# Written-out step orders for every engine, and three shared banks for the retention projections of a two-layer hybrid decoder

### What is the reference?

```python
def _mixer_layer(x, ...):
    hn = _rms_norm(x, norm_w)
    proj = jnp.einsum('btd,de->bte', hn, w_in)
    (r_q, r_k, r_v, r_g, m_q, m_k, m_v, m_o, m_g, m_i, m_f,
     s_u, s_g, a_q, a_g) = jnp.split(proj, SPLIT_IDX, axis=-1)
    ...
    ro, ret_new = _retention(rq, rk, heads(r_v, RET_HEADS), ret_s)   # chunks of 128
    ret_out = _head_norm(ro, ret_gn) * jax.nn.silu(r_g)
    mh, c_new, n_new, m_new = _mlstm(...)                            # chunks of 128
    ml_out = _head_norm(mh * jax.nn.sigmoid(m_o), ml_gn) * jax.nn.silu(m_g)
    sy, s5r_new, s5i_new = _s5(s_u, ...)
    sy = jax.nn.gelu(sy)
    s5_out = sy * jax.nn.sigmoid(sy @ s5_w_glu) * jax.nn.silu(s_g)
    xa_out = _mem_attend(a_q, mem_k, mem_v) * jax.nn.silu(a_g)
    mix = jnp.concatenate([ret_out, ml_out, s5_out, xa_out], axis=-1)
    return x + jnp.einsum('bte,ed->btd', mix, w_out), ...
```

### Which lines change?

The generated order is replaced by eight tables of steps. A step may carry the letters of the engines (P, A, V for TensorE, ScalarE, VectorE) that do it at that place; without letters all three do. `plan` takes the engine and leaves out what isn't its own. The exponential of mLSTM's input gate becomes a step of its own on ScalarE (`p_me`), behind the second query projection. The projections of retention (`p_qk`, `p_rv`, and its `p_gate`), the sample steps `rs`, the memory keys and values, and in layer 0 the S5 inputs and the late norms, rotate over banks 0, 1 and 7. The last attention product of the prompt, `xa_av` of block 3, comes behind the output projection of block 0. The mLSTM projections keep banks 0 and 1.

```diff
--- before.py
+++ after.py
@@ -227,152 +227,134 @@
...
-RS = [("s5d",), ("rs", 0), ("rs", 1), ("s5c", 0), ("memkv",), ("rs", 2), ("s5t",), ("rs", 3), ("s5c", 1), ("rs", 4), ("s5c", 2), ("rs", 5),
-      ("s5c", 3), ("s5c", 4), ("rs", 6), ("rs", 7)] + [("s5c", i) for i in range(5, 9)]
...
-def weave(main, side):
-
-    n, m, j, held = len(main), len(side), 0, False
-    for i, st in enumerate(main):
-        yield st
-        held = st[0] == "x_inter" or held and st[0] not in ("x_sqr", "x_xo")
-        while j < m and not held and j * n < (i + 1) * m:
-            yield side[j]
-            j += 1
-    yield from side[j:]
...
-def period(l, u):
-
-
-
-    def named(kind, unit, st):
-        return [(kind + st[0], l, unit // NBLK, unit % NBLK) + st[1:]] if st is not None else []
-
-    xo, mean, var, fin = ([] if u == 0 else named("x_", u - 1, st) for st in BACK[(u - 1) // NBLK])
-    if u == 2 * NBLK:
-        return xo + mean, var + fin
-    sc0, sc1, tr, av, st0, st1, inter = (named("x_", u, st) for st in (("sc", 0), ("sc", 1), ("tr",), ("av",), ("st", 0), ("st", 1), ("inter",)))
-    xs = xo + sc0 + sc1 + mean + tr + av + st0 + var + st1 + fin + inter
-    ps = projections(l, u + 1)
-    out = []
-    for k, st in enumerate(xs):
-        out += [st] + ps[k * len(ps) // len(xs):(k + 1) * len(ps) // len(xs)]
-    return out
-
-
-def projections(l, u):
-    return [("p_" + st[0], l, u // NBLK, u % NBLK) + st[1:] for st in PROJ[u // NBLK]] if u < 2 * NBLK else []
-
-
-OPEN_RS = [("s5_in", 3), ("rs", 0), ("rs", 1), ("memkv",), ("rs", 2), ("rs", 3), ("s5c", 4), ("rs", 4), ("rs", 5), ("rs", 6), ("rs", 7)] + [("s5c", i) for i in range(5, 9)]
...
-def plan():
-
-    for l in range(DEPTH):
-
-        def of(side):
-            return [(st[0], l) + st[1:] for st in side]
-
-        units = [period(l, u) for u in range(2 * NBLK + 1)]
-        if l == 0:
-            yield from opening(units)
-            yield from weave(sum(units[2:NBLK], []), of(OPEN_RS))
-        else:
-            yield "s5_in_s", l
-            yield from projections(l, 0)[2:]
-            yield "s5_in", l, NBLK - 1
-            yield from projections(l, 0)[:2]
-            yield from weave(sum(units[:NBLK], []), of(RS))
-        yield from weave(sum(units[NBLK:2 * NBLK - 1], []), of(S5))
-        yield from of(LAST)
-        yield from of(attention())
-        for b in range(NBLK if l + 1 < DEPTH else NBLK - 1):
-            for hf in range(2):
-                yield "out", l, b, hf
-                if hf == 0 and b > 0:
-                    yield "norm_b", l + 1, b - 1
-                if hf == 0 and b == 1:
-                    yield "norm_s", l + 1
-            yield "norm_a", l + 1, b
-            if b == 0:
-                yield "out_s", l
-            if b == 2 and l + 1 < DEPTH:
-                yield "prep", l + 1
-        if l + 1 < DEPTH:
-            yield "s5_in", l + 1, 0
-            yield "s5_in", l + 1, 1
-            yield "norm_b", l + 1, NBLK - 1
-            yield "s5_in", l + 1, 2
-        else:
-            yield "outh", 0, 0
-            yield "norm_b", DEPTH, 2
-            yield "outh", 0, 1
-            yield "norm_ah", 0
-            yield "outh", 1, 0
-            yield "norm_bh", 0
-            yield "outh", 1, 1
-            yield "norm_ah", 1
-            yield "norm_bh", 1
+ORDER_OPEN = (
+    ('norm_a', 0, 0), ('norm_b', 0, 0), ('p_qk', 0, 0, 0, 0), ('p_qk', 0, 0, 0, 1), ('p_gate', 0, 0, 0, 0), ('prep', 0), ('norm_a', 0, 1),
+    ('p_gate', 0, 0, 0, 1), ('p_rv', 0, 0, 0, 0), ('p_rv', 0, 0, 0, 1), ('p_rv', 0, 0, 0, 2), ('p_rv', 0, 0, 0, 3), ('norm_b', 0, 1), ('x_sc', 0, 0, 0, 0),
+    ('p_qk', 0, 0, 1, 0), ('s5d', 0), ('x_sc', 0, 0, 0, 1), ('p_qk', 0, 0, 1, 1), ('norm_a', 0, 2), ('norm_b', 0, 2), ('p_rv', 0, 0, 1, 0),
...
+ORDER_OPEN = (
+    ('norm_a', 0, 0), ('norm_b', 0, 0), ('p_qk', 0, 0, 0, 0), ('p_qk', 0, 0, 0, 1), ('p_gate', 0, 0, 0, 0), ('prep', 0), ('norm_a', 0, 1),
+    ('p_gate', 0, 0, 0, 1), ('p_rv', 0, 0, 0, 0), ('p_rv', 0, 0, 0, 1), ('p_rv', 0, 0, 0, 2), ('p_rv', 0, 0, 0, 3), ('norm_b', 0, 1), ('x_sc', 0, 0, 0, 0),
+    ('p_qk', 0, 0, 1, 0), ('s5d', 0), ('x_sc', 0, 0, 0, 1), ('p_qk', 0, 0, 1, 1), ('norm_a', 0, 2), ('norm_b', 0, 2), ('p_rv', 0, 0, 1, 0),
+    ('x_tr', 0, 0, 0), ('x_av', 0, 0, 0), ('p_rv', 0, 0, 1, 1), ('x_st', 0, 0, 0, 0), ('p_rv', 0, 0, 1, 2), ('s5_in', 0, 0), ('p_rv', 0, 0, 1, 3),
+    ('x_inter', 0, 0, 0, 'A'), ('x_st', 0, 0, 0, 1), ('p_gate', 0, 0, 1, 0), ('s5c', 0, 0), ('p_gate', 0, 0, 1, 1), ('x_inter', 0, 0, 0, 'P'),
...
+ORDER_MLSTM0 = (
+    ('s5k', 0), ('p_mf', 0, 1, 1), ('x_sc', 0, 1, 0, 0), ('p_mq', 0, 1, 1, 0), ('s5_samp', 0), ('p_mi', 0, 1, 1), ('x_sc', 0, 1, 0, 1), ('x_tr', 0, 1, 0),
+    ('p_mq', 0, 1, 1, 1), ('x_av', 0, 1, 0), ('p_me', 0, 1, 1), ('s5v', 0, 0), ('x_st', 0, 1, 0, 0), ('p_mk', 0, 1, 1, 0), ('s5x', 0, 0),
+    ('p_mk', 0, 1, 1, 1), ('p_mv', 0, 1, 1, 0), ('x_var', 0, 0, 3), ('s5v', 0, 1), ('p_mv', 0, 1, 1, 1), ('x_st', 0, 1, 0, 1), ('x_fin', 0, 0, 3),
...
+ORDER_ATT0 = (
+    ('xa_sc', 0, 0, 0), ('xa_q', 0, 1, 0), ('xa_sc', 0, 0, 1), ('xk', 0, 0), ('ms', 0, 5, 'A'), ('xa_av', 0, 0, 0), ('xa_g', 0, 1, 0), ('s5_out', 0, 0, 0),
+    ('xa_g', 0, 1, 1), ('ms', 0, 5, 'PV'), ('s5_out', 0, 0, 1), ('xk', 0, 1), ('xk', 0, 2), ('xk', 0, 3), ('xa_q', 0, 1, 1), ('xa_sc', 0, 1, 0),
...
+ORDER_OUT0 = (
+    ('out', 0, 0, 0), ('out', 0, 0, 1), ('xe', 0), ('norm_a', 1, 0), ('out_s', 0), ('xa_av', 0, 3, 1), ('out', 0, 1, 0), ('norm_b', 1, 0), ('out', 0, 1, 1),
+    ('norm_s', 1), ('out', 0, 2, 0), ('norm_a', 1, 1), ('norm_b', 1, 1), ('out', 0, 2, 1), ('out', 0, 3, 0), ('s5d', 1), ('norm_a', 1, 2), ('prep', 1),
+    ('out', 0, 3, 1), ('norm_b', 1, 2), ('norm_a', 1, 3), ('s5_in', 1, 0), ('s5_in', 1, 1), ('norm_b', 1, 3, 'PA'), ('rs', 1, 0), ('s5_in', 1, 2),
+    ('p_rv', 1, 0, 0, 0),
+)
+
+ORDER_RET1 = (
+    ('s5_in_s', 1), ('norm_b', 1, 3, 'V'), ('p_rv', 1, 0, 0, 1), ('p_rv', 1, 0, 0, 2), ('p_rv', 1, 0, 0, 3), ('p_gate', 1, 0, 0, 0), ('s5_in', 1, 3),
+    ('rs', 1, 1), ('p_gate', 1, 0, 0, 1), ('p_qk', 1, 0, 0, 0), ('p_qk', 1, 0, 0, 1), ('x_sc', 1, 0, 0, 0), ('p_qk', 1, 0, 1, 0), ('x_sc', 1, 0, 0, 1),
+    ('p_qk', 1, 0, 1, 1), ('p_rv', 1, 0, 1, 0), ('x_tr', 1, 0, 0), ('x_av', 1, 0, 0), ('p_rv', 1, 0, 1, 1), ('x_st', 1, 0, 0, 0), ('p_rv', 1, 0, 1, 2),
+    ('p_rv', 1, 0, 1, 3), ('x_st', 1, 0, 0, 1), ('s5c', 1, 0), ('p_gate', 1, 0, 1, 0), ('x_inter', 1, 0, 0), ('x_sqr', 1, 0, 0), ('p_gate', 1, 0, 1, 1),
+    ('x_sc', 1, 0, 1, 0), ('memkv', 1, 'A'), ('rs', 1, 2), ('memkv', 1, 'PV'), ('x_sc', 1, 0, 1, 1), ('p_qk', 1, 0, 2, 0), ('p_qk', 1, 0, 2, 1),
+    ('p_rv', 1, 0, 2, 0), ('x_tr', 1, 0, 1), ('p_rv', 1, 0, 2, 1), ('x_av', 1, 0, 1), ('s5t', 1), ('x_st', 1, 0, 1, 0), ('x_var', 1, 0, 0), ('rs', 1, 3),
+    ('p_rv', 1, 0, 2, 2), ('x_st', 1, 0, 1, 1), ('p_rv', 1, 0, 2, 3), ('x_fin', 1, 0, 0), ('p_gate', 1, 0, 2, 0), ('s5c', 1, 1), ('x_inter', 1, 0, 1),
+    ('rs', 1, 4), ('x_sqr', 1, 0, 1), ('x_sc', 1, 0, 2, 0), ('p_gate', 1, 0, 2, 1), ('p_qk', 1, 0, 3, 0), ('x_sc', 1, 0, 2, 1), ('p_qk', 1, 0, 3, 1),
+    ('p_rv', 1, 0, 3, 0), ('s5c', 1, 2), ('x_tr', 1, 0, 2), ('x_av', 1, 0, 2), ('p_rv', 1, 0, 3, 1), ('rs', 1, 5, 'PV'), ('x_st', 1, 0, 2, 0),
+    ('x_var', 1, 0, 1), ('rs', 1, 5, 'A'), ('p_rv', 1, 0, 3, 2), ('s5c', 1, 3), ('p_rv', 1, 0, 3, 3), ('x_st', 1, 0, 2, 1), ('x_fin', 1, 0, 1),
+    ('p_gate', 1, 0, 3, 0), ('x_inter', 1, 0, 2), ('rs', 1, 6, 'P'), ('p_gate', 1, 0, 3, 1, 'P'), ('s5c', 1, 4), ('x_sc', 1, 0, 3, 0, 'P'),
+    ('x_sqr', 1, 0, 2), ('p_gate', 1, 0, 3, 1, 'A'), ('rs', 1, 6, 'AV'), ('p_mf', 1, 1, 0), ('p_mq', 1, 1, 0, 0), ('x_sc', 1, 0, 3, 1, 'P'), ('rs', 1, 7),
+    ('x_sc', 1, 0, 3, 0, 'V'), ('x_sc', 1, 0, 3, 1, 'V'), ('p_mi', 1, 1, 0), ('s5c', 1, 5), ('x_tr', 1, 0, 3), ('p_mq', 1, 1, 0, 1), ('p_me', 1, 1, 0),
+    ('x_av', 1, 0, 3), ('p_mk', 1, 1, 0, 0), ('x_st', 1, 0, 3, 0), ('p_mk', 1, 1, 0, 1), ('p_mv', 1, 1, 0, 0), ('x_var', 1, 0, 2), ('s5c', 1, 6),
+    ('p_mv', 1, 1, 0, 1), ('s5c', 1, 7), ('p_mo', 1, 1, 0, 0), ('p_mo', 1, 1, 0, 1), ('x_st', 1, 0, 3, 1), ('x_fin', 1, 0, 2), ('p_gate', 1, 1, 0, 0),
+    ('s5c', 1, 8), ('x_inter', 1, 0, 3), ('x_sqr', 1, 0, 3), ('p_gate', 1, 1, 0, 1),
+)
+
...
+ORDER_OUT1 = (
+    ('out', 1, 0, 0), ('out', 1, 0, 1), ('xe', 1), ('norm_a', 2, 0), ('out_s', 1), ('xa_av', 1, 3, 1), ('out', 1, 1, 0), ('norm_b', 2, 0), ('out', 1, 1, 1),
+    ('norm_s', 2), ('out', 1, 2, 0), ('norm_a', 2, 1), ('norm_b', 2, 1), ('out', 1, 2, 1), ('norm_a', 2, 2), ('outh', 0, 0), ('norm_b', 2, 2),
+    ('outh', 0, 1), ('norm_ah', 0), ('outh', 1, 0), ('norm_bh', 0), ('outh', 1, 1), ('norm_ah', 1), ('norm_bh', 1),
+)
+
+
+def plan(engine):
+
+    for order in (ORDER_OPEN, ORDER_MLSTM0, ORDER_ATT0, ORDER_OUT0, ORDER_RET1, ORDER_MLSTM1, ORDER_ATT1, ORDER_OUT1):
+        for name, *arg in order:
+            on = arg.pop() if isinstance(arg[-1], str) else "PAV"
+            if engine in on:
+                yield name, *arg
 
 
 def build():
...
@@ -787,7 +769,7 @@
 
```

(62 more changed lines are left out.)

32 lines of the change are left out of this document (25 added, 7 removed), and 16 rows, old and new, of tables (ORDER_ATT0, ORDER_ATT1, samples).

### Where does the old version spend its time?

One profiled execution on the slowest core, in us unless ns is written; L12 is line 12 of the kernel. 1 busy time (PEld: TensorE's weight loads), 2 busy tenths in 40 slices (PEclk: granted clock), 3 DMA queues, 4 the chain that ended last, 5 costly groups with the idle time before them and its releaser, 6 DMA issues.

```text
span 1042.1 us, 19667 instructions; the slowest of 8 cores (1035.2 to 1042.1 us)
## 1 busy us (share of the span) xinstructions
PE 815.6 (78%) x6972; PEld 403.2 (39%) x6972; DVE 670.6 (64%) x1378; ACT 466.4 (45%) x742; POOL 116.2 (11%) x165
## 2 busy tenths in 40 slices
...
GB/s 204 204 235 61 81 44 113 110 5 8 2 2 21 55 205 30 202 236 202 295 166 195 83 106 95 28 39 10 1 2 22 1 123 142 107 225 175 64 242 165
DMA packets 86895, 112.11 MB, mean 108 GB/s; under 512 B 10192, under 2 KB 57488, under 8 KB 85776
## 3 DMA queue, kind: packets, MB, share of 16 engines
...
## 4 chain that ended last, share of the span: by engine, by line
PE 56%; DVE 17%; issue 11%; ACT 9%; DMA 6%; DVEq 1%; POOL 0%; ACTq 0%; SPq 0%; POOLq 0%
PE ps L765 27%; PE ps L1149 10%; DMA s_wch<-w_in 5%; DVE s_wch L1684 4%; PE ps L771 3%; DVE s_F L1684 3%; ACT L1334 1%; DVE s_hnT L1692 1%; PE ps L795 1%; PE ps L897 1%; PE ps L954 1%; PE ps L992 1%; DVE s_mix L1692 1%; DVE s_F L1692 1%; ACT s_F L1339 1%
## 5 line engine op out<-in xcount | busy, mean ns | idle before, releaser
L765 PE MATMUL ps<-s_hnT,s_wch 128*128 128x512 bf16 x1536 | 406.5, 421 | 53.1 <-DMA s_wch<-w_in 16.5
L765 PEld LDWEIGHTS ps<-s_hnT,s_wch 128*128 128x128 bf16 x1536 | 153.5, 106 | 265.8 <-issue 135.7
L1334 ACT ACT_TABLE_LOAD x83 | 106.5, 1283 | 2.5 <-PEq L379 1.1
L1149 PE MATMUL ps<-s_mix,s_wch 128*128 128x512 bf16 x336 | 85.3, 386 | 3.6 <-DVE s_mixs L1684 3.6
L771 PE MATMUL ps<-s_wch,s_hnT 128*128 128x260 bf16 (+1 forms) x512 | 67.7, 284 | 10.2 <-DVE s_F L1684 7.6
L1684 DVE TENSOR_TENSOR s_F<-ps,s_F 128x512 f32<-128x512 f32 x72 | 46.2, 684 | 41.6 <-PE ps L765 14.8
L771 PEld LDWEIGHTS ps<-s_wch,s_hnT 128*128 128x128 bf16 x512 | 49.2, 101 | 23.0 <-issue 12.9
L1684 DVE TENSOR_TENSOR s_ET<-ps,s_kf 128x512 bf16<-128x512 f32 x64 | 41.1, 683 | 23.9 <-PE ps L897 22.9
L1339 ACT ACTIVATE s_gt<-ps 128x512 bf16<-128x512 f32 x32 | 18.9, 597 | 70.2 <-PE ps L765 64.8
L1149 PEld LDWEIGHTS ps<-s_mix,s_wch 128*128 128x128 bf16 x336 | 32.8, 99 | 43.3 <-issue 5.9
L2341 POOL DMA_DIRECT2D s_wch<-w_in x14 | 12.5, 896 | 313.7 <-PE ps L784 91.8
...
## 6 DMA issues: line engine op xcount, KB each, us to landing
...
```

The lines of the kernel that those rows point to most:

```text
L765: ins = e.matmul(ps[:, :], lhsT=wb[:, kt, c0:c0 + 128], rhs=hnT[:, kt, ts(b)], start=(kt == 0), stop=(kt == 7))
L1149: ins = e.matmul(ps[:, :], lhsT=wo[:, kt, cc(dt_ % 4)], rhs=mixt(kt, b), start=(kt == 0), stop=(kt == 7))
L1334: e.preload_act_table_set(home)
```

### How fast was the old version?

| | before |
|---|---|
| median of three runs | 1046.21 us |
| profiled execution, its own time | 1043.78 us |
| its span on the slowest core | 1042.1 us |
| spans of the eight cores | 1035.2 to 1042.1 us |
| mean granted TensorE clock, by core | 0.904 to 0.913 |
| TensorE matmul busy | 815.6 us (78%) |
| VectorE busy | 670.6 us (64%) |
| ScalarE busy | 466.4 us (45%) |
| GpSimd busy | 116.2 us (11%) |
| moved by DMA | 112.11 MB |

### What was predicted before the run?

It took retention to be bound by too few accumulator banks, with no engine full. From 1046 us, 13 us for the bank and perhaps 2 us for the joins gave 1031 us, range 1012 to 1049 us.

### Did it help?

New time over old: 0.9504, so faster.

The kernel takes 994.19 us (991.67 to 995.34, four runs) against 1046.22 us before in the same comparison. The ratio is 0.9504, with a 95% interval of 0.9471 to 0.9537: 52 us less. It lies outside the predicted range, on its faster side. Some executions are slower, at a lower granted clock; the medians in us take them in and the ratios leave them out, so where the two differ the ratio counts.

A forecast was written before the change was run, and what follows sets the result against it.

The forecast's parts named there:

- The bank term: Retention, both layers: sharing banks 0, 1 and 7 recovers a quarter of 51 us of TensorE idle time, 13 us.
- waits for weights: Retention: 16.5 us of the 67.6 us idle that no bank helps, taken off to leave 51 us.
- The failed step: Retention: TensorE idle 36.9 us and 30.7 us read as a pipeline short of room, with projections cycling over two accumulator banks.
- the joins of attention and output: Last attention product taken behind the first output block, where the join stalled little: perhaps 2 us more gained.
- The clock: Retention: a denser matrix engine may be granted more than 0.83 clock, bringing more gain; no size given.
- mLSTM wouldn't move: mLSTM stages, both layers: order nearly as it was, so their 120 us each should not move.
- The feared queueing of projections behind sample steps in shared banks: Sixteen sample steps lose 1.5 us each, 24 us less 15 us gained, ending about 1055 us; chance of slower 0.13.

### Why was the prediction wrong?

The direction was right and the size was not: 15 us were forecast and 52 us came.

**The main cause.** The gain comes from where steps stand in each engine's list. With all the written-out orders and the old banks the kernel took 1001.27 us against 1043.74 us, so 42.5 of the 52 us need no third bank. VectorE takes its steps strictly as listed. In the kernel before it stood 10.46 us on one norm statistic of ScalarE, with the second block's state updates, the S5 constants and the next block's steps behind it; with two norm statistics moved ahead of a few projections that wait was 0.61 us and the kernel about 12 us (1.2%) faster. In layer 1, moving ScalarE's squares ahead of a gate projection and giving VectorE ready sample work in the meantime took away waits of 9.1 us (mean of the eight cores) and gave 5 us (0.5%), with TensorE's order untouched. The two edits together, nine moved steps, gave 1.65% and the orders of retention alone 2.2%, about 23 us, of the 4.15% of all orders. So it is shown that the orders gave the gain. That VectorE's blocked time is the reason is shown for layer 1's squares; for the norm statistics it is likely, as TensorE's and ScalarE's steps were moved there too. For the remaining 2.5% no single wait was tested.

The Trainium skill says in "DVE: scalar operands, raw-bit mode, write accounting and state across instructions", section 5, "Flops that outlive an instruction", that the queue of the DVE, which is VectorE, is one in-order queue. The trace agrees: in the wait of 6.19 us before layer 1's squares, 5.9 us of sample work stood behind the waiting product, and ran ahead of it once it was listed first.

**The bank term.** The prediction gave 13 us to the third accumulator bank of the retention projections and sample steps, as a quarter of TensorE's recoverable idle time in retention. The size was about right: alone the bank made the kernel 10.6 us faster (1033.14 against 1043.74 us), and on top of the new orders 7.1 us. That it came so near is in part luck. The quarter was taken without a row behind it, and with the bank alone TensorE's idle time in retention fell by only 6.1 of 81.0 us. The stretches that the idle time was read from, 60 to 210 us and 560 to 680 us, weren't the stages either. By the marks retention runs from 70 to 247 us and from 588 to 729 us, with 81.0 us idle instead of 67.6 us, and of the 16.5 us of waits for weights that were taken off, 8.8 us lie ahead of 60 us. The reason given, projections running ahead, is supported: with the retention projections alone back on two banks, retention of layer 0 took 156.1 us on the median core, against 150.5 us with three banks and 154.6 us with every bank put back, and the whole kernel had a ratio of 0.9565 to the kernel before, between 0.9504 with three banks and 0.9585 with every bank put back.

**The failed step.** The prediction read TensorE's idle time in retention as a shortage of banks. It said that the change spreads the sample and S5 steps otherwise, and then gave that no term in its sum; it priced only the banks, and 2 us for the joins of attention and output. The moves looked small in the diff, mostly a step changing places with a neighbour. The missing term is 42.5 us. Where a good part of it would come from, though not its size, could have been seen in VectorE's waits in retention of layer 0: 14.1 us on the norm statistics, 8.3 us on the squares and 6.8 us on the memory values, where they became 0.8, 1.1 and 2.3 us. The prediction read TensorE's idle time by amount and asked how much of it a bank could give back, and didn't ask what VectorE stood on.

**The clock.** With the whole change TensorE's idle time in the two retention stages fell by 30.0 us (81.0 to 51.0), and its busy time by 17.0 us more, for nearly the same matmuls (2596 and 2637). The granted clock there rose from 0.84 to 0.90 in layer 0 and from 0.86 to 0.88 in layer 1 while the engine's gaps shrank; 1.00 is the 2.4 GHz level, and an average below it says that part of the stretch ran at 1.2 GHz. The prediction had named this effect and given it no number.

**What held, and what nearly did.** The prediction held that mLSTM wouldn't move. Its stretches up to the last block moved a little, 114.5 to 113.5 us in layer 0 and 117.3 to 112.4 us in layer 1, 5.9 us together. The feared queueing of projections behind sample steps in shared banks, which was to cost 24 us, didn't outweigh the third bank's gain: the bank alone made the kernel 1.0% faster.

**The joins, and what was given back.** The orders of attention and output alone changed nothing (ratio 1.0002). On the slowest core layer 0's attention even grew, from 71.1 to 77.9 us. Of the eight cores all took 71.1 to 71.4 us there before, and 63.3 to 77.9 us after, 67.1 us on the median: five cores gained, two stayed, and the slowest one gave back 6.8 us of what retention had saved. The chain of the slowest core in that stage, first before and then after:

```profile
by line: PE ps L765 30.8%; issue 12.8%; PE ps L1108 5.6%; PE ps L1297 5.3%; PE ps L1125 5.1%; PE ps L1077 4.5%; ACT s_vr L1339 4.0%; PE ps L1085 4.0%; ACT s_ET L1339 3.4%; ACT s_kbuf L1339 3.3%; DVE s_wch L1684 3.1%; DVE s_F L1684 2.8%; PE 
```

```profile
by line: DMA s_F<-cv 41.1%; DMA o_smlc<-s_wch 37.9%; PE ps L1107 4.2%; issue 2.9%; PE ps L1067 2.6%; PE ps L1279 1.9%; PE ps L1072 1.1%; DVE s_mix L1674 1.1%; ACT s_F L1564 0.8%; DVE s_F L1666 0.8%; ACT s_kbuf L1321 0.8%; ACT s_F L1321 0.8%
```

The first covers 401 to 472 us, the second 371 to 449 us. Matmuls led the chain before; the load of cached values and the store of the mLSTM sample state lead it now. The same stretches by engine show the DMA engines busy for 87% of the stage before and for 93% after (the last columns are granted clock, DMA share and GB/s):

```profile
401.00:472.00 71.00, 56.02 (x349) 19.87 (x347) 39.29 (x76) 46.84 (x73) 8.90 (x14) 0.93 0.87 179
371.00:449.00 78.00, 57.35 (x338) 19.99 (x336) 31.36 (x61) 45.43 (x72) 7.18 (x13) 0.85 0.93 163
```

**What stays open.** Orders of retention gave 2.2% and those of attention and output none, while all orders gave 4.15%. mLSTM's tables were not tried alone; its stages are 5.1 us shorter with all orders. Layer 1's attention took 74.8 us before, 69.8 us with the orders of attention and output alone and 65.4 us with all orders and the old banks (medians of the eight cores), so about half of that gain appears only when the tables act together. Why is not shown. Nor is it shown why the last stretch, behind the first output matmul of layer 1, grew from 81.5 to 84.3 us. The medians of the kernel before were 1043.74, 1051.68 and 1048.53 us in the three comparisons of the experiments, so ratios are the safer measure across them.
